# Gate projections partly moved beside the forgetting heads, in tiles of 256 columns, and the residual gate applied to the output products

## The chip, the cores and the metric

One Trainium2 chip, all 8 NeuronCores. Each core runs the same program on two of the 16 blocks of 128 tokens as its own (block c and block c + 8) and computes keys and values of all 2048 tokens itself. The metric is the device time in microseconds of the slowest core. TensorE is called PE in the profile, VectorE DVE, ScalarE ACT, GpSimd POOL, and SyncE SP (its queue issues every DMA).

## The reference

One decoder layer: h = adaLN(RMSNorm(x); c); one projection of h whose columns are split into a sliding-window branch, a forgetting branch and two merge gates; an output projection; a final RMSNorm. Cut to what matters here:

```python
ada = c @ w_ada + b_ada
shift, scale, gate = jnp.split(ada, 3, axis=-1)
h = rms_norm(x, g_norm) * (1.0 + scale) + shift
qa, ka, va, za, qb, kb, vb, fb, zb, ga, gb = split_cols(h @ w_in, IN_SPLITS)
att_a = sliding_window_gqa_sinks(rope(qa), rope(ka), va, sinks)   # 8 query heads, window 128
att_b = forgetting_attention(qb, kb, vb, cumsum(log_sigmoid(fb + b_f)))  # 8 heads, all 2048 keys
y_a = (att_a * silu(za)) @ w_o_swa
y_b = (att_b * silu(zb)) @ w_o_fox
merged = sigmoid(ga) * y_a + sigmoid(gb) * y_b
x = x + gate[:, None, :] * (merged @ w_out)
return rms_norm(x, g_final)
```

Everything is fp32. Shapes: d_model 1024, 2048 tokens, head size 64, ga and gb 1024 columns each.

## The kernel before

Every fp32 product is made of parts: a high part (rounded to fp32r) and a low part (the rest), and three matmuls hi x hi, hi x lo, lo x hi (`three`, lines 873 to 877). Weights come in units of 512 KB: SP loads a unit into one of three `raw` buffers (line 630), ScalarE writes its high part (line 1212), VectorE and POOL write one half each of its low part (line 577). `wd_hi`/`wd_lo` hold two units.

The first stage (to about 250 us) makes keys and values of all tokens and stores them in HBM. The change does not touch it. The second stage is one list of steps that `second_stage()` writes out by hand; each engine walks through that list and does its own part of every step in that order, so the order of the list is the order of each engine's queue, SP's and POOL's too. Semaphores with constant counts order the engines against each other. An engine that waits in a step does nothing of later steps.

The steps in question:

- `piece` (PE): half a unit of a tile's projection, own tokens: before, 2 blocks x 3 matmuls of 512 columns. Four tiles (qb, qa, za, zb) come first, then four gate tiles g0 to g3 of 512 columns: 16 units, 32 pieces, of 6 matmuls each. `tile_out` (ACT, line 1349) copies a finished gate tile to `g_st`, SP stores it to HBM (line 743); `load_gates` (line 739) brings all of them back near the end. After a unit's second piece stands `split` of the unit two further on (high part on ACT, low halves on DVE and POOL, and SP's next load).
- `score` (PE, then maximum on DVE, lines 1711/1715), `exp` (ACT, line 1393), `turn_p` (PE transposes four 128x128 blocks of probabilities, ACT copies them, line 1403, DVE writes the low part, line 1720), `value` (PE, lines 1142/1146 forgetting, 1136 sliding). A sliding head has one score, turn and value; a forgetting head has six of each (0 to 5).
- `inverse` (DVE: 1/denominator; POOL scales z with it), `head_out` (the value bank is read and its two rows of parts added), `gate_heads` (two heads times silu(z): PE turn, DVE product, POOL parts).
- `load_k`, `load_v`: SP loads a forgetting head's keys (1.5 MB) and values (1 MB) into one of two buffers; `load_k(h)` waits for the last score of head h-2, `load_v(h)` for its last value.

Order before: all eight sliding heads, each beside 4 (head 0: 3 and 2) of the 32 gate pieces; then the forgetting heads, where between turn g and value g stand two other turns (`if len(waiting) > 2: value()`), turns rotate over three PSUM banks and four buffers of turned probabilities (in `h_own`, free once the gate products are done), and the scores of head i+1 are issued in rounds 0 to 3 of head i. Around forgetting head 7 the output products `y` of the sliding branch begin; then `y` of the forgetting branch, `merge`, `turn_m`, the 8 units of w_out (`out`), `residual`, `roots`, `normalize`.

In `head_out` of a forgetting head ACT reads the value bank twice (lines 1413 and 1417, 512 columns each) and frees it; POOL adds (line 844), then adds the pairs into `att` (line 850). In a sliding head ACT copies one half and DVE adds the other (line 1745) and frees the bank. The first value of the next head waits for `value_free`.

`weigh` (DVE, line 1782) multiplies each raw unit of w_out, 128x1024, with the residual gate `c_row` before ACT makes its high part. `residual` (DVE, line 1796) adds x to the output products, once for block 0 (1024 columns), twice for block 1 (512 each).

```python
    for i in range(NH, last):
        if i + 2 <= last:
            order.append(("load_k", i + 2 - NH))
        turn(i, 0)
        order.extend([("exp", i, 4), ("score", i + 1, 0), ("score", i + 1, 1), ("exp", i, 5)])
        turn(i, 1)
```

## Time and profile before

| what | value |
| --- | --- |
| median of 3 runs | 528.85 us (528.28 to 529.11) |
| the profiled execution's own time | 527.15 us |
| its span on core 4, the slowest | 525.3 us (8 cores: 515.3 to 525.3) |
| PE busy | 458.3 us, 87% of the span |
| DVE, ACT, POOL busy | 358.7, 253.5, 179.1 us |
| DMA | 101.12 MB, mean 192 GB/s |

The profile shows one execution on the slowest core. A busy PE is not a PE at its peak: matmuls overlap, so the distance from one start to the next is the price of one, not its duration. PEclk is the granted clock of TensorE as a share of its full 2.4 GHz. What stands in brackets behind a row is the engine's idle time before it and what ended it; "issue" means that no work of another engine ended it.

### The profile page before, as it was taken

To read this page: it belongs to the slowest core of one execution; us is meant where nothing else is said; L and a number is where in the kernel's file an instruction comes from. 1 tells how busy PE (TensorE), PEld (TensorE's weight loads), DVE (VectorE), ACT (ScalarE), POOL (GpSimd) and SP (SyncE) were. 2 spreads that over 40 slices of the span, in tenths; PEclk is the share of its full clock that TensorE was granted. 3 is DMA by queue.
4 is the path that set the end of the run, shared out by engine and by line. 5 is a ranking of instruction groups with operands and counts; after the bars stand their busy time and mean duration, and the time that the engine had idled before them with its cause. 6 is when DMAs were issued, how large, how long until landed. Compare 5 with 4: busy or idle time off the path is not lost.

```text
span 525.3 us, 7601 instructions; the slowest of 8 cores (515.3 to 525.3 us)
## 1 busy us (share of the span) xinstructions
PE 458.3 (87%) x2626; PEld 383.2 (73%) x2630; DVE 358.7 (68%) x677; ACT 253.5 (48%) x481; POOL 179.1 (34%) x190
## 2 busy tenths in 40 slices
PE   2256699999999999999889999999967999999892
PEld 0135698999898989999667777767745767787662
DVE  1998776747777768764496545545665888747984
ACT  2223542515150514331554766565575988884432
POOL 3143431111111110231246745665412533258353
PEclk9977889999999999999989999999997999999998
DMA  7997459584668576544634453886788888823731
GB/s 210 315 329 240 148 153 224 134 256 129 179 182 258 148 217 168 154 117 111 189 132 153 139 166 115 226 249 209 239 205 250 282 248 283 304 80 121 245 116 80
DMA packets 54032, 101.12 MB, mean 192 GB/s; under 512 B 5781, under 2 KB 37973, under 8 KB 50134
## 3 DMA queue, kind: packets, MB, share of 16 engines
q1 hardware_dynamic: 53994, 100.63, 63.8%
q8 instruction: 21, 0.34, 0.3%
q14 instruction: 17, 0.14, 0.1%
HBM read 76.35 MB, written 24.26 MB: 192 GB/s over the span
## 4 chain that ended last, share of the span: by engine, by line
PE 53%; DVE 19%; DMA 9%; ACT 7%; issue 6%; POOL 3%; SPq 1%; ACTq 0%; DVEq 0%; POOLq 0%
PE ps L875 11%; PE ps L877 11%; PE ps L876 11%; PE ps L902 6%; DMA raw<-in_w_units 4%; DMA xt<-in_x_t 4%; DVE ada_w L1511 3%; DVE acc L1463 3%; PE ps L1121 3%; PE ps L903 3%; PE ps L1142 2%; ACT p L1393 2%; PE ps L1103 1%; ACT wd_hi L1212 1%; ACT h_own L1403 1%
## 5 line engine op out<-in xcount | busy, mean ns | idle before, releaser
L577 POOL TENSOR_TENSOR wd_lo<-raw,wd_hi 128x512 fp32r<-128x512 f32 (+1 forms) x44 | 71.7, 1630 | 73.3 <-ACT wd_hi L1212 72.5
L902 PE MATMUL ps<-h_ring,wk_hi 128*128 128x512 f32 x224 | 79.3, 397 | 2.2 <-DVE k_sum L1496 2.2
L806 POOL TENSOR_TENSOR k_lo<-k_sum,k_hi 128x256 fp32r<-128x256 f32 x32 | 23.4, 737 | 149.5 <-ACT k_hi L1247 149.5
L577 DVE TENSOR_TENSOR wd_lo<-raw,wd_hi 128x512 fp32r<-128x512 f32 x42 | 35.5, 847 | 47.8 <-ACT wd_hi L1212 47.5
L1212 ACT ACTIVATE wd_hi<-raw 128x1024 fp32r<-128x1024 f32 x44 | 46.3, 1056 | 44.2 <-PE ps L877 30.5
L875 PE MATMUL ps<-wv_hi,h_ring 128*128 128x264 f32 (+1 forms) x224 | 64.1, 286 | 0.7 <-DVE v_st L1506 0.7
L876 PE MATMUL ps<-wv_lo,h_ring 128*128 128x264 f32 (+1 forms) x224 | 63.2, 282 | 0.0
L877 PE MATMUL ps<-wv_hi,h_ring 128*128 128x264 f32 (+1 forms) x224 | 63.2, 282 | 0.0
L903 PE MATMUL ps<-h_ring,wk_lo 128*128 128x256 f32 x224 | 62.7, 280 | 0.0
L1247 ACT ACTIVATE k_hi<-k_sum 128x256 fp32r<-128x256 f32 x32 | 13.4, 417 | 101.4 <-DMA k_lo_rows<-k_lo 55.8
L875 PE MATMUL ps<-wd_hi,h_own 128*128 128x512 f32 (+1 forms) x144 | 58.1, 404 | 4.2 <-DVE wd_lo L577 3.5
L877 PE MATMUL ps<-wd_hi,h_own 128*128 128x512 f32 (+1 forms) x144 | 55.6, 386 | 0.0
L876 PE MATMUL ps<-wd_lo,h_own 128*128 128x512 f32 (+1 forms) x144 | 55.5, 385 | 0.0
L902 PEld LDWEIGHTS ps<-h_ring,wk_hi 128*128 128x128 f32 x224 | 42.0, 187 | 11.7 <-DVE k_sum L1496 2.5
L875 PEld LDWEIGHTS ps<-wv_hi,h_ring 128*128 128x128 f32 x224 | 42.2, 188 | 1.1 <-DVE v_st L1506 0.9
L1720 DVE TENSOR_TENSOR h_own<-ps,h_own 128x512 fp32r<-128x512 f32 x48 | 32.8, 687 | 14.5 <-ACT h_own L1403 14.3
L903 PEld LDWEIGHTS ps<-h_ring,wk_lo 128*128 128x128 f32 x224 | 42.3, 189 | 0.0
L1496 DVE TENSOR_REDUCE k_sum<-ps 128x256 f32<-128x512 f32 x32 | 21.6, 690 | 30.2 <-PE ps L903 29.4
L876 PEld LDWEIGHTS ps<-wv_lo,h_ring 128*128 128x128 f32 x224 | 42.2, 188 | 0.0
L877 PEld LDWEIGHTS ps<-wv_hi,h_ring 128*128 128x128 f32 x224 | 42.1, 188 | 0.0
L1121 PE MATMUL ps<-ident,p 128*128 128x128 f32 x224 | 34.2, 276 | 2.8 <-DVE h_own L1720 2.1
L1711 DVE TENSOR_REDUCE part_max<-ps 128x1 f32<-128x512 f32 x48 | 31.4, 682 | 7.5 <-PE ps L1106 7.0
(246 smaller groups left out, 1100.6 us busy)
## 6 DMA issues: line engine op xcount, KB each, us to landing
raw<-in_w_units SPq DMA_DIRECT2D x62, 512.0 KB, 5.0
ada_w<-in_ada_t SPq DMA_DIRECT2D x8, 1025.0 KB, 13.3
xt<-in_x_t SPq DMA_DIRECT2D x8, 1024.0 KB, 8.7
k_hi_twice<-k_hi SPq DMA_DIRECT2D x128, 64.0 KB, 2.4
v_parts<-v_st SPq DMA_DIRECT2D x16, 512.0 KB, 3.9
kA<-k_hi_twice SPq DMA_DIRECT2D x8, 1024.0 KB
v<-v_parts SPq DMA_DIRECT2D x8, 1024.0 KB, 7.0
k_lo_rows<-k_lo SPq DMA_DIRECT2D x32, 128.0 KB, 2.5
```

What stands on the lines that cost most here:

```text
L577: engine.tensor_tensor(lo[:, cols], raw_of(u)[:, cols], f32(hi[:, cols]), ALU.subtract).then_inc(done, 1)
L806: gp.tensor_tensor(k_lo[:, idx % 2, :], k_sum[:, idx % 2, :], f32(k_hi[:, idx % 2, :]), ALU.subtract).then_inc(k_lo_ready, 1)
L875: nc.tensor.matmul(o, hi, w_hi, start=begin, stop=False)
L876: nc.tensor.matmul(o, hi, w_lo, start=False, stop=False)
L877: return nc.tensor.matmul(o, lo, w_hi, start=False, stop=end)
L902: nc.tensor.matmul(o, wk_hi[:, k, cols], h[:, k, :], start=(k == 0), stop=False)
L903: return nc.tensor.matmul(o[:, 0:PT_], wk_lo[:, k, cols], h[:, k, 0:PT_], start=False, stop=(k == KT - 1))
L1121: last = nc.tensor.transpose(ps[:, turn_bank[key], s * P:(s + 1) * P], p[:, i % 2, a:a + P], ident[:])
L1212: nc.scalar.activation(unit_parts(u)[0], raw_of(u), ACT.Copy).then_inc(unit_hi, 1)
L1496: nc.vector.tensor_reduce(k_sum[:, idx % 2, :], src, AX.X, ALU.add).then_inc(k_summed, 1)
L1711: last = nc.vector.reduce_max(part_max[:, r, c:c + 1], bank, AX.X)
L1720: nc.vector.tensor_tensor(pt_of(n)[:, :, 1, :], ps[:, turn_bank[key], :].rearrange("p (s t) -> p s t", s=4), f32(pt_of(n)[:, :, 0, :]), AL ...
```

## The change

Gate tiles become eight of 256 columns with two units of 512 KB each; a piece (half a unit) is 2 groups of contraction x 2 blocks x 3 matmuls of 256 columns, 12 in all, into one PSUM bank (TILE0) that all gate tiles share. Sliding heads stay first, with 14 pieces beside and behind them; 18 stand beside forgetting heads 0 to 5, three each. `h_own` therefore stays in use: turned probabilities have two buffers (`pt`), turns two banks, and one turn instead of two stands between a turn and its value. Scores of head i+1 are spread over rounds 0 to 5. Sliding heads keep their probabilities in `kva`. `head_out` becomes one reduction on DVE that adds the pairs of rows straight from the bank into `head_rows` and frees the bank, a copy of 64x256 on ACT, one addition of 64x256 on POOL. `weigh` goes; `residual` multiplies the products with `c_row` before it adds x. (`beside_head` names a count of pieces per forgetting head; `side` is None for every head, as the heads follow each other.) Cut to its core:

```diff
-TILES = ("qb", "qa", "za", "zb", "g0", "g1", "g2", "g3")
+TILES = ("qb", "qa", "za", "zb")
+GATE_TILES = tuple(f"g{i}" for i in range(8))
...
+    def value():
+        i, g = waiting.pop(0)
+        kind, h = HEADS[i]
+        order.append(("value", i, g))
+        if g == GROUPS[kind] - 1:
+            order.append(("head_out", i))
+            if h % 2:
+                due.append(4 * kind + h // 2)
     def turn(i, g):
         order.append(("turn_p", i, g))
         waiting.append((i, g))
-        if len(waiting) > 2:
+        if len(waiting) > 1:
             value()
+    f0 = AT[FOX, 0]
+    order.extend([("score", 0, 0), ("exp", 0, 0)])
+    piece(2)
+    order.extend([("score", 1, 0), ("load_k", 0)])
+    for i in range(f0 - 1):
+        turn(i, 0)
+        order.extend([("inverse", i), ("exp", i + 1, 0)])
+        piece(1 + (i % 2 == 0))
+        if i == 1:
+            order.append(("load_v", 0))
+        elif i == 4:
+            order.append(("load_k", 1))
+        if i + 2 < f0:
+            order.append(("score", i + 2, 0))
+        gate()
+    order.extend([("score", f0, c) for c in range(3)])
+    order.extend([("exp", f0, 0), ("score", f0, 3)])
+    turn(f0 - 1, 0)
+    order.extend([("inverse", f0 - 1), ("exp", f0, 1), ("score", f0, 4), ("score", f0, 5)])
+    piece(1)
+    gate()
+    order.extend([("exp", f0, 2), ("exp", f0, 3)])
+    last = AT[FOX, NH - 1]
+    beside_head = (3, 3, 3, 3, 3, 3, 0)
+    for f, count in enumerate(beside_head):
+        i, n = AT[FOX, f], AT[FOX, f + 1]
+        side = i + 1 if n > i + 1 else None
+        share = [count > 3, count > 0, count > 2, count > 4, count > 1]
+        if f + 2 < NH:
+            order.append(("load_k", f + 2))
+        turn(i, 0)
...
+        order.extend([("exp", i, 4), ("score", n, 0)])
+        piece(share[0])
+        turn(i, 1)
+        order.extend([("load_v", f + 1), ("exp", i, 5), ("score", n, 1)])
...
+        piece(share[1])
+        turn(i, 2)
+        order.extend([("score", n, 2), ("exp", n, 0), ("inverse", i)])
+        piece(share[2])
+        turn(i, 3)
+        gate()
+        order.extend([("score", n, 3), ("exp", n, 1)])
+        if f >= NH - 2 - 1:
+            order.append(("split", U_OA + f - (NH - 3)))
+        turn(i, 4)
+        order.append(("score", n, 4))
+        piece(share[3])
+        turn(i, 5)
+        order.append(("score", n, 5))
...
+        order.append(("exp", n, 2))
+        piece(share[4])
+        order.append(("exp", n, 3))
...
-    order.extend([("y", 1, 0, 0), ("y", 1, 0, 1), ("gate_heads", last // 2), ("weigh", 0), ("split", U_OB + 3)])
+    order.extend([("y", 1, 0, 0), ("y", 1, 0, 1), ("gate_heads", due.pop(0)), ("split", U_OB + 3)])
...
-    heads_from, fox_from = turn_no["turn_p", 0, 0], turn_no["turn_p", NH, 0]
-    turn_bank = {x: (TURN, VALUE)[n % 2] if n < heads_from else TURN if n < fox_from else (TURN, TILE0, TILE0 + 1)[(n - fox_from) % 3]
-                 for x, n in turn_no.items()}
+    heads_from = turn_no["turn_p", 0, 0]
+    turn_bank = {x: (TURN, VALUE)[n % 2] if n < heads_from else (TURN, TILE0 + 1)[(n - heads_from) % 2] for x, n in turn_no.items()}
...
-    tile_bank = [TILE0, V_BANK, TILE0, V_BANK, TILE0, V_BANK, TILE0, TILE0]
+    tile_bank = [TILE0, V_BANK, TILE0, V_BANK] + [TILE0] * len(GATE_TILES)
...
@@ def pt_of(n) @@
-            if n < NH:
-                return pt[:, n % 2]
-            k = 2 * ((n - NH) % 4)
-            return h_own[:, k:k + 2, :].rearrange("p k (s a t) -> p (k s) a t", s=2, a=2)
+            return pt[:, n % 2]
...
@@ gpsimd, head_out @@
-                        gp.wait_ge(value_free, i + 1)
-                        if kind == FOX:
-                            nc.gpsimd.tensor_tensor(moved[mine, :], g_st[mine, 0, :], moved[mine, :], ALU.add).then_inc(rows_added, 1)
...
+                        gp.wait_ge(moved_ready, i + 1)
...
+                        nc.gpsimd.tensor_tensor(att[mine, kind, :], head_rows[mine, :], moved[mine, :], ALU.add).then_inc(att_ready, 1)
@@ tensor, piece @@
+                            for kq in (k, k + 1):
+                                cols = slice(kk * CH + (kq - k) * PT_, kk * CH + (kq - k + 1) * PT_)
+                                for b in range(2):
+                                    last = three(ps[:, tile_bank[d], b * PT_:(b + 1) * PT_], h_own[:, kq, b * P:(b + 1) * P], h_own[:, kq, PT_ + b * P:PT_ + (b + 1) * P],
+                                                 wd_of(0, u)[:, cols], wd_of(1, u)[:, cols], kq == 0 and b == 0, kq == KT - 1 and b == 1)
@@ scalar, head_out @@
+                        act.wait_ge(value_free, i + 1)
...
-                        nc.scalar.activation(moved[mine, :], ps[other, VALUE, :], ACT.Copy).then_inc(moved_ready, 1)
-                        if kind == FOX:
...
-                            nc.scalar.activation(g_st[mine, 0, :], ps[mine, VALUE, :], ACT.Copy).then_inc(value_free, 1)
+                        nc.scalar.activation(moved[mine, :], head_rows[other, :], ACT.Copy).then_inc(moved_ready, 1)
@@ vector, head_out @@
+                        dv.wait_ge(used_p, value_no["value", i, GROUPS[kind] - 1] + 1)
...
+                        nc.vector.tensor_reduce(head_rows[:].rearrange("p (b t) -> p b t", b=2), ps[:, VALUE, :].rearrange("p (b a t) -> p b t a", b=2, a=2),
+                                                AX.X, ALU.add).then_inc(value_free, 1)
@@ vector, weigh and residual @@
-                        nc.vector.tensor_tensor(raw_of(u), raw_of(u), c_row[:, 0:D], ALU.mult).then_inc(weighed, 1)
...
-                            nc.vector.tensor_tensor(res[:, b, cols], out_products[:, cols], x_own[:, b, cols], ALU.add).then_inc(res_ready, 1)
+                            step_(nc.vector.tensor_tensor(res[:, b, cols], out_products[:, cols], c_row[:, cols], ALU.mult))
+                            nc.vector.tensor_tensor(res[:, b, cols], res[:, b, cols], x_own[:, b, cols], ALU.add).then_inc(res_ready, 1)
```

## Rows read from the trace of the kernel before

**Rows 1.** Stages: length; busy us of PE, PEld, DVE, ACT, POOL; PEclk; DMA share; GB/s

```profile
309.93:379.74 69.81, 67.94 (x314) 52.26 (x316) 39.14 (x75) 41.93 (x85) 39.77 (x45) 1.00 0.70 205
379.74:456.45 76.71, 66.54 (x380) 49.23 (x378) 58.85 (x124) 60.44 (x139) 23.85 (x36) 0.96 0.84 263
456.45:515.90 59.45, 55.34 (x258) 43.06 (x258) 42.55 (x51) 31.79 (x44) 30.73 (x24) 1.00 0.38 131
396.50:400.90 4.40, 4.33 (x15) 3.45 (x16) 2.07 (x4) 0.91 (x2) 0.00 (x0) 0.50 0.94 266
401.00:451.10 50.10, 47.55 (x282) 35.37 (x281) 43.01 (x91) 45.19 (x105) 18.49 (x26) 1.00 0.84 275
```

**Rows 2.** Timeline at head 2's first score: start, us, engine, line; wait in brackets

```profile
396.57 0.76 PE L1103 MATMUL ps<-kA,qA_fox 128*128 128x512 f32 x1 [6.24 <-issue]
```

**Rows 3.** Timeline of one forgetting head

```profile
443.38 0.60 ACT L1403 ACTIVATE h_own<-ps 128x512 fp32r<-128x512 f32 x1 [0.18 <-PE ps L1121]
...
443.64 0.39 PE L1103 MATMUL ps<-kA,qA_fox 128*128 128x512 f32 x1
...
444.01 0.69 DVE L1720 TENSOR_TENSOR h_own<-ps,h_own 128x512 fp32r<-128x512 f32 x1 [0.16 <-ACT h_own L1403]
...
444.11 0.60 PE L1121 MATMUL ps<-ident,p 128*128 128x128 f32 x4
...
444.46 0.71 PE L1142 MATMUL ps<-h_own,v 128*128 128x512 f32 x2
...
444.74 0.60 ACT L1403 ACTIVATE h_own<-ps 128x512 fp32r<-128x512 f32 x1 [0.77 <-PE ps L1121]
...
445.01 0.60 PE L1121 MATMUL ps<-ident,p 128*128 128x128 f32 x4
...
445.53 0.69 ACT L1393 ACTIVATE p<-ps,neg_m 128x512 f32<-128x512 f32 x1 [0.19 <-DVE neg_m L1715]
...
446.45 0.63 PE L1121 MATMUL ps<-ident,p 128*128 128x128 f32 x4 [0.37 <-DVE h_own L1720]
...
447.83 0.71 ACT L1393 ACTIVATE p<-ps,neg_m 128x512 f32<-128x512 f32 x1
...
448.49 0.71 ACT L1393 ACTIVATE p<-ps,neg_m 128x512 f32<-128x512 f32 x1
...
448.81 0.72 PE L1146 MATMUL ps<-h_own,v 128*128 128x256 f32 x4
...
449.37 0.39 PE L1103 MATMUL ps<-kA,qA_fox 128*128 128x512 f32 x1
...
450.42 0.59 ACT L1417 ACTIVATE g_st<-ps 64x512 f32<-64x512 f32 x1
...
451.06 0.73 PE L1142 MATMUL ps<-h_own,v 128*128 128x512 f32 x2
```

**Rows 4.** Timeline of TensorE in the sliding stage

```profile
309.93 0.47 PE L1090 MATMUL ps<-wkA,qA_swa 128*128 128x256 f32 x1
...
311.27 0.50 PE L875 MATMUL ps<-wd_hi,h_own 128*128 128x512 f32 x1
...
332.67 0.40 PE L875 MATMUL ps<-wd_hi,h_own 128*128 128x512 f32 x1
...
335.46 0.60 PE L1121 MATMUL ps<-ident,p 128*128 128x128 f32 x4
```

**Rows 5.** Groups by line, whole span: busy us, mean ns, idle before and releaser

```profile
L1212 ACT ACTIVATE wd_hi<-raw 128x1024 fp32r<-128x1024 f32 x44 | 46.3, 1056 | 44.2 <-PE ps L877 30.5 <-DMA raw<-in_w_units 7.4 <-DVE raw L1782 6.3
...
L577 DVE TENSOR_TENSOR wd_lo<-raw,wd_hi 128x512 fp32r<-128x512 f32 x42 | 35.5, 847 | 47.8 <-ACT wd_hi L1212 47.5
...
L1711 DVE TENSOR_REDUCE part_max<-ps 128x1 f32<-128x512 f32 x48 | 31.4, 682 | 7.5 <-PE ps L1106 7.0 <-PE ps L1104 0.5
...
L1782 DVE TENSOR_TENSOR raw<-raw,c_row 128x1024 f32<-128x1024 f32 x8 | 10.4, 1295 | 2.0 <-DMA raw<-in_w_units 1.9
```

**Rows 6.** Waits in the tail: us in total, times, longest

```profile
PE ps L875 <- POOL az_lo L867: 1.2, 1, 1.2
```

More of the change, by code:

```diff
@@ L123, in tile_steps @@
     def tile_steps(d):
-        return [[("piece", d, u, kk)] + ([("tile_out", d)] if (u, kk) == (3, 1) else [])
-                + ([("split", U_TILE + 4 * d + u + WD)] if kk and 4 * d + u + WD < 4 * len(TILES) else [])
-                for u in range(4) for kk in range(2)]
+        units = units_of(d)
+        return [[("piece", d, n, kk)] + ([("tile_out", d)] if (u, kk) == (units[-1], 1) else [])
+                + ([("split", u + WD)] if kk and u + WD < U_OA else [])
+                for n, u in enumerate(units) for kk in range(2)]
     beside = {
@@ L134, in second_stage @@
     }
-    for d in range(4):
+    for d in range(len(TILES)):
         for n, g in enumerate(tile_steps(d)):
@@ L190, in turn, with gate @@
         waiting.append((i, g))
[L191 removed]
+        if len(waiting) > 1:
             value()
[L194 to L212 removed]
+    def gate():
+        if due:
+            order.append(("gate_heads", due.pop(0)))
@@ L214, in second_stage @@
             order.extend([("fetch", u) for u in LATE_FETCH])
-        turn(i, 4)
-        order.append(("exp", i + 1, 2))
-        turn(i, 5)
-        order.append(("exp", i + 1, 3))
     turn(last, 0)
@@ L252, in second_stage @@
     order.extend([("residual", 0), ("residual", 1), ("roots",), ("normalize",)])
-    assert not pieces
+    assert not pieces and not due and not waiting
     return order
@@ L807, in _ @@
                 for step, *what in order:
+                    key = (step, *what)
                     if step == "split":
```

256 lines of the change are left out of this document (115 added, 141 removed).

## The prediction

> **What bounds the kernel now.** I read busy times by stage first. The change reaches three stages: the sliding heads, from the first sliding score at 309.93 to the first turn of forgetting head 0 at 379.74 (69.8 us); the forgetting heads, from there to the first turn of head 7 at 456.45 (76.7 us); and the tail to 515.90 [rows 1]. TensorE is busy 67.9 of 69.8 us in the first: the gate pieces fill it. Work that moves out of it takes its time along, so what the change can win must come from idle time of TensorE elsewhere. In the second stage that idle time is of two kinds. One wait of 6.24 us stands before the scores of head 2, and after it TensorE's granted clock is 0.50 (its level of 1.2 GHz) until 400.9 [rows 1, 2]; no work of another engine ends it, and what those scores still lack is the keys of head 2, loaded in a crowd with head 1's values and head 3's keys. The rest is a small repeated loss per head: heads come every 10.00 us (turns 0 at 446.45 and 456.45), and the turn at 446.45 and the value product at 451.06 start late behind ScalarE [rows 1, 3].
>
> **Prices.** A piece of today is six matmuls of 512 columns: two take 332.67 to 335.46, so 1.40 us each [rows 4]. A new piece has twelve of 256. Of equal columns, two of 512 take 444.46 to 445.01 = 0.55 and four of 256 take 448.81 to 449.37 = 0.56 [rows 3]: 0.03 more for a piece. I take 1.45, bounds 1.40 and 1.50; for 32 pieces +1.6 us (0 to +3.2).
> The Trainium skill has a rule against this step (Perfetto Trace Analysis, Matmuls: larger matmuls are more efficient than smaller ones), and its page "TensorE: Matmul & The Clock Gate", Back-to-back issue gap, gives 2.5 ns of fixed gap per isolated matmul; by that the 192 extra ones would be an estimated 0.5 us. The sum doesn't use it.
> A turn holds TensorE 0.36 us (444.11 to 444.46), a value product 0.55, a forgetting score 0.47 (443.64 to 444.11). From a turn's start its copy begins at +0.63 (444.11, 444.74), the low part on VectorE 0.63 after the copy (443.38, 444.01), lasting 0.69: the value product can follow 1.96 us after its turn. An exp releases the turn behind it at +0.92 (445.53, 446.45); exps follow each other every 0.66 (447.83, 448.49) [rows 3]. A unit's high part is 1.06 on ScalarE, its low half 0.85 and a maximum 0.68 on VectorE [rows 5]. Walking the queues of the kernel before from turn 5 at 445.01 with these gives the next value 0 at +6.1; it starts at +6.05 (451.06) [rows 3].
>
> **Sliding stage, with 14 pieces instead of 32.** A sliding head without pieces holds TensorE 2.4 us (turn, value, a score of 1.34 [rows 4], half a gate turn); with two pieces 5.4, with one 3.9. But the one-piece head now has a longer chain elsewhere: turn, copy, low part, then the new reduction of the previous head's rows on VectorE (0.69 as the low part, which reads as many columns; bounds 0.60 and 0.85), its copy on ScalarE (0.35; bounds 0.30 and 0.60, half and all of a copy of 512 columns), then the exp: 4.2 us. In the last round a piece begins a new tile while the one bank of the gate tiles is not yet copied out, its copy waiting behind the exp: +2.4. Sum: opening 5.8, three two-piece rounds 15.8, three one-piece rounds 12.9, the last round with the first forgetting scores 8.4, and 8.0 from turn 7 to turn 0 of forgetting head 0 (the 14th piece, its unit's high part and the maximum of score 5 stand before exp 2). That is 50.9 instead of 69.8: -18.9, where 18 pieces are 25.2.
>
> **Forgetting stage, with 18 pieces more.** Work of TensorE per head: 6 x (0.36 + 0.55) + 6 x 0.49 + gate 0.1 = 8.5, with three pieces 12.9. Today 1.5 us of stall come on top of 8.5. The new order adds four waits; times are from turn 5 of the head before.
> First, score 5 moves from the middle of a head into its last round: copy 5 to 1.2, low part to 1.9, maximum to 2.5, its negation, exp 2 at 2.7; so turn 0 comes at 3.65 instead of 1.44. Work covers it until 2.85: 0.8 lost.
> Second, value 0 waits for the value bank, which VectorE now reads, behind the low part of turn 0: copy 4.3 to 4.9, low part to 5.5, reduction to 6.2, value 0 at 6.25, against work until 5.45: 0.8 lost. Where a unit's high part (3.4 to 4.45) stands before exp 3, all of that is later and value 0 comes at 7.05: 1.6 lost.
> Third, where a unit ends in round 2, its high part (12.6 to 13.65) and low half (to 14.5) stand before copy and low part of turn 3 (to 15.2). Turns have two banks now, and the gate turn took the other: turn 4 waits from 14.0 to 15.25.
> Fourth, at a lag of one turn instead of two, a value has 1.96 us to wait and 1.4 us of other work where a round has no piece: 0.2 to 0.5 per head.
> A head whose unit ends in round 1 so takes 14.7, one whose unit ends in round 2 takes 16.9. Head 0 from its turn 0: 12.3; heads 1 to 4: 14.7 + 16.9 + 14.7 + 16.9; head 5, which splits an output unit too: 15.0; head 6, without pieces but with the same: 14.2; to turn 0 of head 7: 3.7; the tile copies on ScalarE, four of 0.6, half absorbed: 1.2. Sum 109.6 against 76.7: +32.9.
> The wait for keys is gone in this: the keys of head 2 are asked for at the start of head 0 and needed 15 us later, with 3.3 MB due in that time, below the 263 GB/s that the stage moves now [rows 1]. In SP's queue load_v stands behind its predecessor's last split and its value bank is free a round before, so it holds back no weights. POOL loses 1.3 us of addition per forgetting head and gains 1.6 x 1.5 of low halves; it has 24 of 77 us busy [rows 1].
>
> **Tail.** The eight weighings leave VectorE (8 x 1.3 [rows 5]). TensorE's gaps behind them among the out products are some 1.8 us in all; bounds 0 and 3. POOL's addition in head_out goes, and with it the 1.2 us wait on az_lo [rows 6]. Against this the residual gate's products stand in the last chain: reads of 1024 and twice 512 columns before the additions, 0.69 for the last half and 1.3 of queue from block 0: +2.0 (0.7 to 2.7). Head 7 opens about as now. Tail: -1.0.
>
> **Sum.** -18.9 + 32.9 - 1.0 = +13.0 on the profiled execution's 527.15: 540.2. The median of the runs is 528.85, 1.7 above it: 542. Its own range is 533 to 549: most of the +13 is some forty stalls of 0.2 to 1.6 us, each walked.
>
> **Rivals.**
> (a) Faster: ScalarE and VectorE find their time beside the pieces, no new stall stands out, and the key wait goes. Then the two stages are today's 146.5, less the 6.7 by which their 76.7 exceed seven heads of 10.0, plus 1.6 for the pieces: 141.4; with the tail -6.1 in all, so 523. It decides at value 0: where turn 0 follows turn 5 within 2.9 us and value 0 follows turn 0 within 1.9, this holds. For it: VectorE is busy 59 and ScalarE 60 of 77 us [rows 1], and with the pieces both would be under 70% of the longer stage. Against it: at 446.45 and 451.06 TensorE waits already, at a lag of two. 0.17.
> The Trainium skill states this rival as a strategy (Perfetto Trace Analysis, Optimization Strategy: where the most-contended engine changes over a kernel's regimes, interleaving them may help); here TensorE is the busiest in both.
> (b) The key wait stays, as the stage also carries nine gate units of 0.5 MB: +6.7, so 549. 0.12.
> (c) The clock: many short waits let TensorE fall to 0.50 as after 396.5, where 4.3 us of work would have been 2.2; two or three such stretches are +5: 547. Against it: from 401 to 451 TensorE waits in every head and the clock is 1.00 [rows 1]. 0.07.
> (d) Gains and stalls cancel: 0.04.
> The forecast itself: 0.60.
>
> **Numbers.** A measurement of this kernel can tell about 0.2%, 1.1 us, from no change. Slower: 0.60 + 0.12 + 0.07 = 0.79; same 0.04; faster 0.17. The range, 522 to 551, holds the forecast, (b), (c), (d) and the near part of (a).
>
> **What would show it.** In the changed profile: a sliding stage near 51 us; forgetting heads 14.7 and 16.9 us apart in turn; turn 0 some 3.6 after turn 5; value 0 some 2.6 after turn 0, behind VectorE's reduction; turn 4 late in every second head; no wait of 6 us for keys; out products almost without gaps; the last residual later behind the last product by 2 us. Heads of 13.5 us or less would make the prediction wrong; a wait for keys or a granted clock of 0.50 in the stage would speak for (b) or (c).

## The result, and the profile after

The changed kernel takes 555.78 us (median of 4 runs, 553.55 to 557.26), beside 528.98 us for the kernel before on the same chip: a ratio of 1.051, 95% interval 1.046 to 1.055. The forecast was 542.0 with a range of 522 to 551; slower was right, by twice what was forecast. The execution profiled after took 554.92 us, 27.8 more than the one of before. Of the kernels below, e6 to e9 ran on a chip on which the kernel before itself took 544.38 us at a lower granted clock, so their times have no ratio here and are read by their stages.

Busy times by stage, changed kernel, slowest core (columns as in [rows 1]). The first three lines are the sliding heads, the forgetting heads and the tail up to the last product; then two stretches of 6.5 us in the forgetting stage, and heads 3 and 4:

```profile
311.30:369.50 58.20, 46.58 (x290) 39.23 (x288) 31.01 (x67) 30.87 (x76) 26.05 (x37) 0.91 0.52 159
369.50:481.20 111.70, 95.22 (x603) 79.10 (x603) 69.73 (x139) 67.32 (x148) 30.50 (x39) 0.96 0.77 225
481.20:540.40 59.20, 55.63 (x254) 43.92 (x254) 30.75 (x45) 29.29 (x40) 27.57 (x21) 0.97 0.40 133
369.50:376.00 6.50, 6.48 (x26) 5.59 (x27) 3.44 (x6) 3.49 (x9) 1.78 (x2) 0.52 0.66 178
404.00:410.50 6.50, 4.77 (x25) 4.14 (x22) 3.71 (x7) 3.16 (x9) 2.24 (x2) 0.74 0.44 145
420.90:435.60 14.70, 13.36 (x91) 11.38 (x92) 9.59 (x19) 9.60 (x22) 3.08 (x4) 1.00 0.77 232
435.60:452.50 16.90, 13.73 (x94) 11.49 (x95) 10.56 (x21) 10.44 (x23) 5.90 (x7) 1.00 0.70 218
```

Against [rows 1] the sliding stage gives back 11.6 us (69.8 to 58.2) and the forgetting stage takes 35.0 more (76.7 to 111.7). TensorE was busy 67.9 of 69.8 us in the sliding stage; now it is busy 46.6 of 58.2. So that stage is no longer filled by TensorE: it has become a chain through the other engines. Of the 27.6 us by which the slowest core's span grew, 1.4 lie ahead of the first sliding score, -11.6 and +35.0 in the two stages, -0.3 in the tail up to the end of the last product, and 3.1 behind it.

**The forgetting heads.** The waits of TensorE in that stage (columns: us in total, times, longest), changed kernel:

```profile
PE ps L1161 <- ACT p L1434: 7.6, 8, 2.0
PE ps L1182 <- DVE head_rows L1778: 5.4, 6, 1.7
PE ps L1161 <- DVE pt L1753: 3.9, 4, 1.4
```

L1161 are the turns, L1182 the value products of a forgetting head, L1434 the exponentials, L1778 the reduction that frees the value bank. The first line is turn 0 behind exp 2, the second value 0 behind the reduction, the third mostly turn 4 behind the low part of turn 3, whose bank it needs, as a gate turn stands in the other one. From the timeline of head 4:

```profile
435.49 0.63 PE L1161 MATMUL ps<-ident,p 128*128 128x128 f32 x4 [0.78 <-ACT p L1434]
...
438.83 0.73 PE L1182 MATMUL ps<-pt,v 128*128 128x512 f32 x2 [1.24 <-DVE head_rows L1778]
...
447.14 0.66 PE L1161 MATMUL ps<-ident,p 128*128 128x128 f32 x4 [1.37 <-DVE pt L1753]
```

and what VectorE did ahead of the second and the third:

```profile
436.33 0.69 DVE L609 TENSOR_TENSOR wd_lo<-raw,wd_hi 128x512 fp32r<-128x512 f32 x1 [1.79 <-ACT wd_hi L1249]
437.49 0.69 DVE L1753 TENSOR_TENSOR pt<-ps,pt 128x512 fp32r<-128x512 f32 x1 [0.47 <-ACT pt L1442]
438.09 0.68 DVE L1778 TENSOR_REDUCE head_rows<-ps 128x256 f32<-128x512 f32 x1
...
445.79 0.69 DVE L609 TENSOR_TENSOR wd_lo<-raw,wd_hi 128x512 fp32r<-128x512 f32 x1 [1.66 <-ACT wd_hi L1249]
446.40 0.68 DVE L1753 TENSOR_TENSOR pt<-ps,pt 128x512 fp32r<-128x512 f32 x1
```

Value 0 starts 3.3 us after turn 0 here, and turn 4 is 1.4 us late behind a unit's low half and the low part that queues behind it. The reader should note that no engine is full: VectorE is busy 70 and ScalarE 67 of 111.7 us. It is their order that TensorE waits for.

**The sliding heads.** ScalarE, VectorE and TensorE ahead of the turn of 350.31, for which TensorE waited 2.26 us (the turn before it, here called turn i, stands at 344.27):

```profile
344.21 1.05 ACT L1249 ACTIVATE wd_hi<-raw 128x1024 fp32r<-128x1024 f32 x1
345.16 0.59 ACT L1442 ACTIVATE pt<-ps 128x512 fp32r<-128x512 f32 x1
348.71 0.41 ACT L1450 ACTIVATE moved<-head_rows 64x256 f32<-64x256 f32 x1 [2.96 <-DVE head_rows L1778]
349.14 0.47 ACT L1422 ACTIVATE kva<-ps,neg_m 128x256 f32<-128x256 f32 x1
```

```profile
345.29 0.69 DVE L609 TENSOR_TENSOR wd_lo<-raw,wd_hi 128x512 fp32r<-128x512 f32 x1 [2.39 <-ACT wd_hi L1249]
345.90 0.68 DVE L1741 TENSOR_REDUCE part_max<-ps 128x2 f32<-128x512 f32 x1
346.62 0.53 DVE L1742 TENSOR_SCALAR neg_m<-part_max,sink 128x2 f32<-128x2 f32 x1
347.07 0.41 DVE L1787 TENSOR_TENSOR az<-att,ps 128x256 f32<-128x256 f32 x1
347.40 0.68 DVE L1753 TENSOR_TENSOR pt<-ps,pt 128x512 fp32r<-128x512 f32 x1
348.00 0.68 DVE L1778 TENSOR_REDUCE head_rows<-ps 128x256 f32<-128x512 f32 x1
```

```profile
350.31 0.63 PE L1161 MATMUL ps<-ident,kva 128*128 128x128 f32 x4 [2.26 <-ACT kva L1422]
```

The reduction of head i-1 stands on VectorE behind the low half of a gate unit, the maximum of head i+1, its negation, a gate product and the low part of turn i. The copy `moved` on ScalarE waits 2.96 us for it, and the exponential of head i+1, whose maximum was ready at 347.15, stands behind that copy until 349.14.

The cores differ in this stage, from 54.9 to 58.3 us. Core 4, whose granted clock in it was 0.97:

```profile
306.62:361.53 54.91, 43.95 (x286) 36.70 (x288) 31.27 (x67) 30.91 (x76) 26.09 (x37) 0.97 0.53 170
```

**The end.** The last chain of the residual:

```profile
540.08 0.68 DVE L1826 TENSOR_TENSOR res<-ps,c_row 128x512 f32<-128x512 f32 x1
...
540.33 2.35 POOL L853 TENSOR_TENSOR gates<-res,gf_row 128x1024 f32<-128x1024 f32 x1 [6.03 <-DVE res L1827]
540.80 2.43 DVE L1827 TENSOR_TENSOR res<-res,x_own 128x512 f32<-128x512 f32 x1
...
543.15 0.68 DVE L1826 TENSOR_TENSOR res<-ps,c_row 128x512 f32<-128x512 f32 x1
...
543.86 0.69 DVE L1827 TENSOR_TENSOR res<-res,x_own 128x512 f32<-128x512 f32 x1
```

The same addition of 512 columns takes 0.69 us at 543.86 and 2.43 at 540.80, while an operation of POOL of 2.35 us runs.

### The profile page after: what moved, and what is told of

It reads as the page before. It is cut to its first block, busy times and chain, and to the rows that moved or that the text cites. A ratio compares the mean times of both kernels' runs of the same rounds, so it can differ in the third digit from the quotient of the medians.

```text
span 552.9 us, 8000 instructions; the slowest of 8 cores (543.2 to 552.9 us)
## 1 busy us (share of the span) xinstructions
PE 466.3 (84%) x2822; PEld 400.7 (72%) x2822; DVE 353.6 (64%) x680; ACT 247.8 (45%) x477; POOL 170.0 (31%) x182
## 4 chain that ended last, share of the span: by engine, by line
PE 47%; DVE 22%; ACT 10%; DMA 8%; issue 8%; SPq 2%; POOL 2%; DVEq 0%; ACTq 0%; POOLq 0%
PE ps L905 10%; PE ps L907 10%; PE ps L906 9%; PE ps L932 5%; DMA xt<-in_x_t 3%; DVE ada_w L1544 3%; PE ps L1161 3%; ACT wd_hi L1249 3%; PE ps L1182 3%; PE ps L933 2%; DMA ada_w<-in_ada_t 2%; DVE acc L1496 2%; DVE wd_lo L609 2%; DVE pt L1753 2%; ACT pt L1442 2%
## 5 line engine op out<-in xcount | busy, mean ns | idle before, releaser
L609 POOL TENSOR_TENSOR wd_lo<-raw,wd_hi 128x512 fp32r<-128x512 f32 (+1 forms) x44 | 73.3, 1667 | 96.0 <-ACT wd_hi L1249 95.5
L932 PE MATMUL ps<-h_ring,wk_hi 128*128 128x512 f32 x224 | 80.7, 402 | 2.2 <-DVE k_sum L1529 2.2
L905 PE MATMUL ps<-wd_hi,h_own 128*128 128x256 f32 (+1 forms) x208 | 69.6, 335 | 7.0 <-DVE wd_lo L609 3.6
L906 PE MATMUL ps<-wd_lo,h_own 128*128 128x256 f32 (+1 forms) x208 | 67.6, 325 | 0.0
L907 PE MATMUL ps<-wd_hi,h_own 128*128 128x256 f32 (+1 forms) x208 | 67.5, 325 | 0.0
L609 DVE TENSOR_TENSOR wd_lo<-raw,wd_hi 128x512 fp32r<-128x512 f32 x42 | 30.7, 734 | 56.9 <-ACT wd_hi L1249 56.6
L1753 DVE TENSOR_TENSOR pt<-ps,pt 128x512 fp32r<-128x512 f32 x56 | 38.5, 689 | 38.1 <-ACT pt L1442 37.6
L1284 ACT ACTIVATE k_hi<-k_sum 128x256 fp32r<-128x256 f32 x32 | 13.4, 418 | 100.2 <-DMA k_lo_rows<-k_lo 60.7
L905 PEld LDWEIGHTS ps<-wd_hi,h_own 128*128 128x128 f32 x208 | 41.5, 199 | 12.4 <-issue 3.3
L906 PEld LDWEIGHTS ps<-wd_lo,h_own 128*128 128x128 f32 x208 | 41.6, 200 | 3.0
L907 PEld LDWEIGHTS ps<-wd_hi,h_own 128*128 128x128 f32 x208 | 41.5, 199 | 2.9
L1442 ACT ACTIVATE pt<-ps 128x512 fp32r<-128x512 f32 x56 | 33.2, 595 | 23.0 <-PE ps L1161 22.2
L905 PEld LDWEIGHTS ps<-wv_hi,h_ring 128*128 128x128 f32 x224 | 42.2, 188 | 0.9 <-DVE v_st L1539 0.7
## 6 DMA issues: line engine op xcount, KB each, us to landing
ada_w<-in_ada_t SPq DMA_DIRECT2D x8, 1025.0 KB, 13.9
```

What stands on the lines that cost most here:

```text
L609: engine.tensor_tensor(lo[:, cols], raw_of(u)[:, cols], f32(hi[:, cols]), ALU.subtract).then_inc(done, 1)
L905: nc.tensor.matmul(o, hi, w_hi, start=begin, stop=False)
L906: nc.tensor.matmul(o, hi, w_lo, start=False, stop=False)
L907: return nc.tensor.matmul(o, lo, w_hi, start=False, stop=end)
L932: nc.tensor.matmul(o, wk_hi[:, k, cols], h[:, k, :], start=(k == 0), stop=False)
L1442: nc.scalar.activation(pt_of(n)[:, :, 0, :], ps[:, turn_bank[key], :].rearrange("p (s t) -> p s t", s=4), ACT.Copy).then_inc(turn_act, 1)
```

## The experiments

My theory after the result: the miss lies in the order of the queues of ScalarE and VectorE, in the sliding stage above all, and the loss itself in the order and the buffers of the rebuilt heads. Rivals: the split or the transfers come late, the narrow pieces are dear, the residual's chain is dear. Stage lengths and head lengths given below are medians over the eight cores, worked out from the traces as [rows 1] were cut; a head's length is from its turn 0 to the next head's. Before: sliding 68.3, heads 0 to 6 9.5, 15.1, 10.2, 9.8, 10.0, 9.6, 10.0. After: sliding 57.5, heads 17.0, 14.7, 16.9, 14.7, 16.9, 15.1, 13.7. In the diffs, lines are shortened to what they do.

### e1: the residual gate back on the units

```diff
-  res = out_products * c_row;  res = res + x_own
+  weigh: raw(u) = raw(u) * c_row, ahead of each w_out unit's split
+  res = out_products + x_own
```

> The changed kernel with one part undone: the residual gate multiplies the w_out units again, and the residual is one addition. My theory: the two ways cost about the same. From the last product to the end 12.9 us falls to about 9.7, and the out products' stretch, 23.1, rises to about 25.7, so 555.8 becomes 554 to 556. Rival, the residual chain is what made the change so much dearer than forecast: 550 to 552. A second rival, the weighing is dearer in the new order since it stands in the queue of VectorE: 557 to 559.

Measured: 557.08 us, ratio 1.052 (1.049 to 1.055), against 1.051 for the changed kernel. The stretch of the out products goes from 23.5 to 26.9 us, the one behind the last product from 12.5 to 9.4. So the two ways cost the same within the interval: what the freed VectorE gives, the longer last chain takes. The residual is not the miss.

### e2: the sliding exponential ahead of head_out

```diff
-  turn(i, 0)                      # turn_p, value i-1, head_out i-1
-  ("inverse", i), ("exp", i + 1, 0)
+  ("turn_p", i, 0), ("exp", i + 1, 0)
+  value()                         # value i-1, head_out i-1
+  ("inverse", i)
```

> The changed kernel with one edit in the sliding rounds: the exponential of head i+1 is issued ahead of head_out of head i-1, so on ScalarE it no longer stands behind the copy moved, which waits for the reduction of the value bank, which waits on VectorE behind a maximum and the low part of a turn. My theory: the turn's waits of 2.05, 0.85, 0.97 and 2.64 us (6.5 together) shrink to 1 or 2 in sum; the sliding stage goes from 58.2 to 52 to 54 and the time from 555.8 to 550 to 552. Rival, the late thing is the split of the gate units (weights) or the transfers behind it: sliding stage 57 to 58, time 555 to 556.

Measured: 547.84 us, ratio 1.037 (1.034 to 1.040), 8 us less. Its two stages on the slowest core:

```profile
313.10:362.70 49.60, 43.76 (x291) 36.70 (x288) 31.70 (x67) 31.32 (x76) 26.12 (x37) 0.97 0.57 187
362.70:472.50 109.80, 92.70 (x603) 77.07 (x603) 69.64 (x139) 67.41 (x148) 30.48 (x39) 0.98 0.75 228
```

and ScalarE around its seventh turn:

```profile
347.05 0.48 ACT L1425 ACTIVATE kva<-ps,neg_m 128x256 f32<-128x256 f32 x1 [0.43 <-DVE neg_m L1745]
...
348.28 0.42 ACT L1453 ACTIVATE moved<-head_rows 64x256 f32<-64x256 f32 x1
```

The sliding stage falls to 48.6 (median), more than expected; the forgetting heads keep their lengths to 0.1. The exponential now waits for its own maximum alone, and `moved` finds its rows ready. Nothing about the units or their transfers was changed, so these were not what was late. The gain is larger than the 6.5 us of waits named: the granted clock of the stage, on the slowest core of each run, rises from 0.91 to 0.97 as well.

### e3: the last score ahead of turn 5

```diff
-  ("score", n, 4), piece(share[3]), turn(i, 5), ("score", n, 5)
+  ("score", n, 4), ("score", n, 5), piece(share[3]), turn(i, 5)
```

> The changed kernel with the sixth score chunk of the next forgetting head issued ahead of the sixth turn instead of behind it, so that the maximum and the exponential that the next head's turn 0 waits for are ready about 1.5 us earlier. My theory (the wait of turn 0 is the chain score, maximum, exponential of chunk 2): 1.2 to 1.6 us less in each of 7 heads, forgetting stage from 111.7 to 101 to 104, time 545 to 548. Rival, the chain of ScalarE (turn copies between the exponentials) or the exponential of chunk 3 ahead of value 0 sets the same moment: at most 0.4 us for each head, time 553 to 556.

Measured: 552.07 us, ratio 1.045 (1.040 to 1.050). Heads: 16.2, 13.8, 18.1, 13.8, 17.3, 14.4, 13.0. Five of the seven fall by 0.7 to 0.9; head 2 grows by 1.2, and so does head 4 on half of the cores. Waits of TensorE in its forgetting stage, slowest core:

```profile
PE ps L1181 <- DVE head_rows L1777: 6.6, 6, 2.2
PE ps L1160 <- DVE pt L1752: 3.7, 3, 1.4
PE ps L1160 <- ACT p L1433: 3.5, 3, 2.0
```

The wait of turn 0 is the chain I named: 7.6 us after the change, 3.5 here. But the wait for the value bank grew from 5.4 to 6.6, and the granted clock is 0.91 in head 2 where it takes 18.1 us; head 4 takes 16.5 on the four cores where it has 1.00 and 18.1 on the four where it has 0.91. So less comes back than the chain was shortened by, and the time lies between the two expectations.

### e4: all pieces back in the sliding stage

```diff
-  piece(2) ... piece(1 + (i % 2 == 0));  beside_head = (3, 3, 3, 3, 3, 3, 0)
+  piece(4) ... piece(4 - (i % 4 == 3));  beside_head = (0, 0, 0, 0, 0, 0, 0)
```

> The changed kernel with all 32 half units of 256 columns back in the sliding stage (4 ahead, 3 or 4 in each round, 1 in the last) and none beside the forgetting heads; value accumulation, banks, loads and the residual stay as changed. My theory: in the sliding stage the pieces cover the softmax chains, so 18 more pieces of 1.45 us (26.1 of work) lengthen it by only 13 to 18 us, from 58.2 to 71 to 76, while the forgetting heads fall by the full 4.35 to about 10.3 to 11.5 each, the stage from 111.7 to 76 to 84; time 533 to 543. Rival, pieces cost their own time wherever they stand: sliding 84, forgetting 85, time 555. Second rival, the new turn banks and the shorter lag make heads without pieces wait more than those with (13 us each): forgetting 95, time 551 or more.

Measured: 567.38 us, ratio 1.071 (1.068 to 1.075). My theory fell, and the second rival holds: heads without a piece still take 13.4, 13.0, 13.6, 13.2, 13.7, 13.8, 13.9 us. Waits of TensorE, in the sliding stage (first line) and in the forgetting stage:

```profile
PE ps L905 <- ACT g_st L1387: 8.4, 3, 3.8
```

```profile
PE ps L1161 <- ACT p L1434: 13.4, 7, 2.2
PE ps L1182 <- DVE pt L1753: 4.9, 7, 0.8
```

Seven waits of turn 0, up to 2.2 us each, are there with no piece beside them. So the rebuilt head loses 3.4 to 4.2 us by itself (head 1, with before's wait for keys, aside), and three pieces of 1.37 (the 24 matmuls of two take the changed kernel's TensorE from 339.01 to 341.76 at full clock) lengthen it by only 1.3 to 3.6: in the changed kernel part of the pieces hides in waits that the change made. The narrow pieces are not dear either, as two of before's took 2.79 [rows 4]. The sliding stage, at 82.7, is far longer than before's 68.3 with the same products: the one bank of the gate tiles is copied out behind exponentials, 8.4 us in three waits, and the granted clock is 0.50 behind the first of them (3.0 us of products where TensorE was busy 2.99):

```profile
356.70:359.70 3.00, 2.99 (x14) 2.99 (x15) 0.69 (x1) 0.90 (x1) 1.72 (x1) 0.50 0.26 87
```

### e6, e7, e8: what makes the bare head long

All three start from e4. e6 puts the order of scores and exponentials back as before, e7 the lag of two turns, three turn banks and the ring of four, e8 both.

```diff
 # e6
-  turn 0: S n,0 | turn 1: S n,1 | turn 2: S n,2 | turn 3: S n,3 | turn 4: S n,4 | turn 5: S n,5
+  turn 0: S n,0 n,1 | turn 1: S n,2 n,3 | turn 2: S n,4 | turn 3: S n,5 | turn 4 | turn 5
 # e7
-  if len(waiting) > 1: value();   turn banks (TURN, TILE0 + 1);        pt[:, n % 2]
+  if len(waiting) > 2: value();   turn banks (TURN, TILE0, TILE0 + 1); h_own, four slots
```

> The kernel of e4_pieces_all_in_sliding (567.4 us; forgetting heads of 13.0 to 13.9 with no piece beside them, against 9.6 to 10.2 before) with the order of scores and exponentials in the forgetting heads put back as it was before the change: two scores beside turn 0, two beside turn 1, one each beside turns 2 and 3, so that the last one stands ahead of turn 4. Lag of one turn and two turn banks stay. My theory: the wait of about 2.4 us ahead of turn 0 is this order's, so a head falls to 11.0 to 11.6, the stage from 94.4 to 78 to 82, time 551 to 555. Rival, the two turn banks and the lag of one set the length of a head and the wait only moves to another turn: 12.7 or more a head, time 563 or more.

> The kernel of e4_pieces_all_in_sliding with the other half of the head put back: value products two turns behind, three banks for the turns and the ring of four for the turned probabilities (it lies where the own rows lie, which no piece reads any more); the scores' order stays as changed. My theory: the waits of the value products and of turn 4 (0.8, 1.1, 0.3 and 0.7 us in a head) go, the wait ahead of turn 0 stays: 11.0 to 12.2 a head, time 552 to 560. Rival, the order of the scores alone is what lengthens the head: 13.0 or more, time 565 or more.

> The kernel of e4_pieces_all_in_sliding with both halves of the head put back. My theory: 9.8 to 10.3 us a head as before, stage 70 to 73, time 543 to 547, and what is left against before lies in the sliding stage (one bank for the gate tiles, 82.9 against 68.3). Rival, the new way to free the value bank (a reduction on VectorE, then a copy and an addition) holds the head at 11.5 or more by itself: time 553 or more.

Measured (beside 544.38 for the kernel before): e6 570.38, e7 582.58, e8 562.33 us. Head lengths: e6 11.6, 11.2, 11.5, 11.2, 11.5, 11.8, 12.3; e7 12.2, 13.5, 13.9, 13.5, 13.9, 14.3, 14.6; e8 10.6, 10.5, 10.8, 10.5, 10.8, 10.5, 10.8. The waits of TensorE in e6's forgetting stage:

```profile
PE ps L1181 <- DVE pt L1748: 5.1, 7, 1.3
```

and in e7's:

```profile
PE ps L1167 <- ACT p L1440: 21.3, 8, 3.3
```

The order of the scores is worth 1.6 to 2.2 us a head (1.2 to 1.9 where the granted clock is 1.00 in both): of the 13.4 us of turn 0's waits in e4, the waits view of e6 has 1.4 left. The lag and the banks are worth 0.7 to 1.5 a head once the order is right (e8). Alone they bring next to nothing: turn 0 waits longer, 21.3 us in all, and most heads of e7 run at a lower granted clock. At 1.00 they are worth something alone as well: e7 takes 12.2 us for a head 3 and 12.5 for a head 4 there, e4 13.0 and 13.4. Heads 2 and 4 of e7 on core 5:

```profile
432.85:446.76 13.91, 10.49 (x56) 8.25 (x57) 9.06 (x19) 7.90 (x20) 2.48 (x5) 0.87 0.62 193
460.61:473.09 12.48, 9.05 (x56) 7.06 (x57) 8.97 (x19) 7.90 (x20) 2.48 (x5) 1.00 0.70 219
```

In e6 the stage (81.2) and five of the seven heads came out as my theory had them; most heads of e7 are as long as its rival had them; e8 lies between its two expectations. Some 0.6 to 1.1 us a head are left between e8 and before; the new way of freeing the value bank may account for them, but no run isolates it. The forgetting stages of e6, e7 and e8, slowest core each:

```profile
411.20:492.60 81.40, 70.77 (x387) 49.62 (x388) 64.09 (x132) 57.81 (x137) 16.40 (x31) 1.00 0.86 242
```

```profile
413.00:507.40 94.40, 72.76 (x383) 57.81 (x384) 63.44 (x132) 57.21 (x136) 17.33 (x31) 0.87 0.67 204
```

```profile
412.50:486.80 74.30, 65.21 (x382) 48.09 (x382) 62.29 (x130) 56.13 (x135) 15.03 (x29) 1.00 0.84 243
```

Without the long waits the mean granted clock is 1.00 here; with them it is 0.87.

### e9: before's order of scores, with the pieces

The changed kernel with the edits of e2 and e6.

> The changed kernel (18 pieces beside the forgetting heads) with two orders changed: the sliding exponential ahead of head_out, as in e2_exp_before_moved (547.8 us), and the scores of the forgetting heads in the order of before. My theory: sliding stage 48 to 50; a head with three pieces 13.0 to 14.5, since the pieces then stand where only PE work is left: stage from 108.9 to 93 to 101; time 532 to 540. Rival, the pieces cost their own 4.35 us and the waits of the lag stay: a head 14.5 to 16 , time 543 to 547.

Measured: 569.45 us (before: 544.38). The sliding stage is 48.4, the heads 16.8, 15.1, 19.4, 15.1, 19.2, 15.7, 13.0. The rival holds: beside three pieces the order that saved 2 us a bare head saves nothing. The clock is not the reason: where it is 1.00 in both, heads 1 and 3 take 15.1 us here and 14.7 in e2, head 4 17.8 and 16.9. That the pieces had already been filling that wait is the likely reading.

### e5: the residual alone, on the kernel before

```diff
-  weigh: raw(u) = raw(u) * c_row
-  res = out_products + x_own
+  res = out_products * c_row;  res = res + x_own
```

> The kernel before with the change's third part alone: no weighing of the w_out units, and the residual gate multiplied into the out products. My theory, from e1_weigh_back against the changed kernel (557.1 against 555.8; end 9.4 against 12.5, out products 26.7 against 23.5): the end grows from 9.4 to 12.5, the stretch from turn 0 of the last head to the last product shrinks by 2 to 4, so 0 to 1.5 us less than before. Rival, before has no late weights for it to free: 2 to 3 us more than before.

Measured: ratio 1.003 (0.999 to 1.006): no difference that can be told. Out products 23.5 instead of 26.8, end 12.5 instead of 9.4, as in e1.

### e10: a value load moved, on the kernel before

```diff
-  5: [("load_k", 1)]
+  5: [("load_k", 1)], 6: [("load_v", 1)]        # and no load_v(1) beside head 0's turn 1
```

> The kernel before with one transfer moved: the value rows of the second forgetting head (1 MB) are loaded in the seventh sliding round and not beside turn 1 of the first forgetting head, where they share the queue with the keys of the third head, for which TensorE waits 1.5 to 8 us in the second head (11.3 to 17.7 us, where the others take 9.6 to 10.2). My theory: with 1 MB less beside them the keys land about 4 us earlier: the second head takes 10 to 13.5 us, the time falls by 2 to 5 us, to a ratio of 0.990 to 0.996. Rival, the keys wait for the bandwidth that all eight cores share: the second head keeps its length, ratio 0.998 to 1.002.

Measured: ratio 1.001 (0.998 to 1.004); head 1 takes 15.4 us, before 15.1. The theory fell: a transfer of 1 MB less beside the keys of head 2 does not bring them sooner. The ratio is the rival's, but no run shows that the bandwidth of the other cores is the reason: what holds them in the kernel before stays open. In the kernels with the loads placed as the change has them and no piece beside the heads (e4, e6, e8, e14), head 1 takes at most 1.3 us more than its neighbours on any core.

### e11, e12, e13: the changed kernel with better orders

```diff
 # e11: e2 and
-  ("exp", n, 2), piece(share[4]), ("exp", n, 3)
+  ("exp", n, 2), ("exp", n, 3), piece(share[4])
 # e12: e11 and the edit of e3
 # e13: e12 with exp n,3 behind the piece again, and the split of that piece behind turn(n, 0)
```

> The kernel of e2_exp_before_moved (ratio 1.037) with the exponential of chunk 3 of the next head ahead of the piece, and so of the split's high half on ScalarE. My theory: in heads 0, 2 and 4 (16.9 us) value 0 waits 2.0 us and turn 4 1.35 us, in heads 1 and 3 (14.7) 0.8 and 0.1; with the exponential first, the even heads fall to 15.2 to 16.0 and the others stay within 0.3: 3 to 5 us less in all, ratio 1.028 to 1.031. Rival, the reduction that frees the value bank stands behind the low half on VectorE, not behind ScalarE's work: no head moves by over 0.3, ratio 1.036 to 1.038.

> The changed kernel with three orders changed at once: sliding exponential ahead of head_out, last score of the next head ahead of turn 5, exponential of chunk 3 ahead of the piece. My theory: the gains of the single ones add up (8.0, 3.7 and 3 to 5 us), a time of 15 to 17 us under the changed kernel's, ratio 1.018 to 1.023, still above before, since two turn banks and a lag of one remain and the pieces' cover ends there. Rival, they overlap: ratio 1.028 or more. A ratio under 1.005 would say that moving the pieces pays once the orders are right.

> e12_three_orders (ratio 1.027) with the exponential of chunk 3 back behind the piece and, instead, the split that belongs to the piece ahead of a turn 0 issued behind that turn and the reduction of the value bank. My theory: value 0 in the even heads waits 2.0 us because VectorE has the unit's low half (0.69 us, behind the high half on ScalarE) ahead of the low part of the turn and the reduction; with the split behind, that wait falls to 0.8 as in the odd heads: heads 0, 2 and 4 from 16.0 to 14.6 to 15.2, 2.5 to 4 us in all, ratio 1.019 to 1.023. Rival, value 0 waits for the bank's reduction behind other work of VectorE all the same, or the unit then comes too late for its piece: ratio 1.026 or more.

Measured: e11 544.87 us, ratio 1.034 (1.028 to 1.040), heads as in e2 to 0.2: the rival holds. e12 540.52, ratio 1.027 (1.022 to 1.031), just above what my theory gave: against the changed kernel's 1.051, e2 has 1.4 points, e3 0.6 and e12 2.4, so these two add up, and the third edit brings little. e13 539.66, ratio 1.022 (1.017 to 1.026); heads 16.1, 13.8, 16.3, 13.8, 16.0, 14.3, 13.0, no shorter than in e12 (16.2, 13.8, 17.6, 13.8, 16.0, 14.3, 12.9) but for head 2, which in e12 took 16.0 on three cores (granted clock 1.00) and 17.5 or 17.6 on the others (0.90). Its waits of TensorE in the forgetting stage:

```profile
PE ps L1190 <- DVE head_rows L1786: 4.4, 6, 1.3
PE ps L1169 <- DVE pt L1761: 3.7, 3, 1.4
PE ps L1169 <- ACT p L1442: 3.5, 3, 2.0
PE ps L1190 <- DVE pt L1761: 1.7, 3, 0.8
```

The wait of value 0 shrank by 1.0 us in all and a wait of the next value grew by 0.9: so that split costs the same on either side of the reduction. What makes heads 0, 2 and 4 longer would then be the unit itself on two busy queues, and the wait of turn 4, which no kernel with pieces beside its heads removed; no run isolates it.

### e14: all pieces in the sliding stage, with the best orders

e8 with the edit of e2.

> e8_both_of_before (all 32 pieces in the sliding stage, forgetting heads as before: 10.5 to 10.8 us a head) with the sliding exponential ahead of head_out. My theory: the exponential was late there by little, since four pieces cover it; what lengthens that stage is the one bank of the gate tiles (three waits, 8.4 us) and the half clock behind each: sliding 78 to 83, time at a ratio of 1.020 to 1.033. Rival, the late exponential cost as much there as in the changed kernel: sliding 72 to 75, ratio 1.005 to 1.017, and moving the pieces beside the forgetting heads costs more than it brings.

Measured: 536.70 us, ratio 1.016 (1.012 to 1.021), which is the rival's; sliding stage 78.2, which is my theory's; heads 10.5 to 10.8. Against e4's 82.7 with the same pieces the exponential's place is worth 4.5 us in that stage, most of it through the tile bank, whose copy stands in the same queue: its three waits fall from 8.4 to 4.4 us on the slowest core. The waits, and the stages of sliding and forgetting heads:

```profile
PE ps L909 <- ACT g_st L1391: 4.4, 3, 2.1
```

```profile
311.40:390.60 79.20, 70.92 (x507) 63.33 (x504) 37.05 (x74) 41.39 (x88) 39.22 (x44) 0.96 0.60 184
390.60:466.60 76.00, 65.40 (x383) 48.18 (x383) 62.67 (x130) 56.32 (x135) 15.08 (x29) 1.00 0.84 238
```

e13 and e14 ran on one chip and answer the question of the change itself. Means over the cores, e14 then e13: sliding stage 77.65 and 49.08, forgetting stage 75.13 and 103.54, turn 0 of head 7 to the first out product 32.53 and 36.45. Moving 18 half units takes 28.6 us out of one stage and puts 28.4 into the next, and 3.9 more into the opening of the tail (the intervals of the two ratios overlap, so the stages say more than the times). The 18 are 24.7 us of TensorE at 1.37 each. Beside the forgetting heads the pieces hide nothing net: they need the own rows and the bank that those heads had for their ring of four and their third turn bank.

## Why the prediction missed

**The bound.** That TensorE fills the sliding stage of the kernel before, and that moved work takes its time along, held. The price of a new piece, 1.45 with bounds 1.40 and 1.50, was a little high: 1.37.

**Sliding stage: the step that failed.** Forecast 50.9 us, measured 58.2 on the slowest core, 7.3 of the 13.8 missed. The step was the queue walk of a one-piece head: "turn, copy, low part, then the new reduction of the previous head's rows on VectorE (...), its copy on ScalarE (...), then the exp: 4.2 us". It left out what VectorE has ahead of the low part: the unit's low half (0.69, itself behind the high part on ScalarE), the maximum of head i+1 with its negation (0.68 and 0.53) and the gate product (0.41). So the low part began 3.1 us after its turn (344.27, 347.40), where 1.26 was walked, and the round took 6.0. On the slowest core, turn to turn, the two-piece rounds took 4.6, 7.0 and 6.2 (forecast 15.8 in all, measured 17.8), the one-piece rounds 5.5, 4.2 and 6.0 (12.9; 15.7), the last round 10.1 (8.4), and from turn 7 to head 0 9.1 (8.0). Core 4 shows the walk nearly alone: 54.9 in all, two-piece rounds 16.2, one-piece rounds 16.4, the last 8.5, then 8.2; there 3.5 of the 4.0 missed are the one-piece rounds. The other 3.3 us of the slowest core are clock and bank: it took 7.0 at a granted clock of 0.75 for the round that took 5.3 at 1.00 on core 4 (0.75 of this came back in the next round), waited 2.3 instead of 0.9 for the gate tiles' bank, and had 0.78 instead of 1.00 behind turn 7. e2 takes the chain apart and lands at 48.6, below the 50.9.

**Forgetting stage: right in mechanism and nearly in size.** Forecast +32.9, measured +35.0; as a length 109.6, measured 111.7 on the slowest core and 109.0 as the median of the cores. Heads 1 to 4 came as walked (medians 14.7, 16.9, 14.7, 16.9), turn 0 at 3.7 after turn 5 (forecast 3.65), value 0 at 3.3 after turn 0 where a unit's high part stands before exp 3 (3.4), turn 4 late by 1.4 (1.25). From turn 0 to turn 0 the forecast has 16.0 for head 0 (12.3 and the 3.65 behind turn 5); it took 17.0, and 18.2 on the slowest core, where head 2 took 18.5; on core 5, the one core whose granted clock in head 0 was 1.00, it took 16.2. One row was misread: the exp was said to release the turn of 446.45, but the row names VectorE's low part [rows 3]; the 0.92 us taken from it still fits the changed kernel, where exp 2 starts at 434.57 and turn 0 at 435.49. One cause was wrong in detail: moving exp 3 ahead of the high part (e11) or the split behind the reduction (e13) did not shorten these heads.

**What the sum could not show** is which part is to blame. e4, e6 and e8 do: the new order of scores costs a bare head about 2 us, lag and banks about 1, and the pieces then fill part of what the order left idle.

**The key wait** is gone, as forecast; rival (b) did not happen. e10 shows that I did not know its cause.

**The tail: the second step that failed.** Forecast -1.0, measured +2.8. The step was "Head 7 opens about as now": from its turn 0 to the first out product it takes 35.7 us on the slowest core, before 33.5, where with the 1.2 us of az_lo gone it should have been 32.3. Kernels with the lag of two turns and three banks, e14 and e5, take 32.5 and 33.0; e13, at the lag of one, 36.4, and e6, also at the lag of one but with before's order of scores, 35.5 on core 3 at a granted clock of 1.00; e7, at the lag of two with the new order, 32.6 on core 0. So it is the shorter lag with its banks that runs on into the tail. Among the out products 2.6 us went (forecast 1.8). The last chain grew by 3.1 (forecast 2.0, bounds 0.7 to 2.7: outside); the addition that took 2.43 us beside POOL is what the nearest rows did not have.

Sliding 7.3, forgetting 2.1, tail 3.8 and 1.4 us of a later start are 14.6, against 13.8 missed between medians; the profiled executions differ by 27.8, the medians by 26.8.

**The rivals.** (a), that the pieces hide beside the heads, is refuted: e13 and e14 find nothing hidden, with waits smaller than in the changed kernel. The Trainium skill (Perfetto Trace Analysis, Optimization Strategy) says that interleaving may help where the most-contended engine changes over a kernel; in both stages here it is TensorE, busy 71 of 79.2 us and 65.4 of 76.0 in e14. (c), the clock, happened in part, beside the forecast's own stalls: on the slowest core the clock is 0.52 from 369.5 to 376.0 and 0.74 from 404.0 to 410.5, at the start of head 0 and of head 2. Head 2 took 18.5 us on three of the eight cores (0.91 over the head) and 16.9 on the others (1.00), head 0 18.2 at 0.83 and 16.2 at 1.00. With the two stretches of the sliding stage named above that is some 5 us on the slowest core, an estimate from cores of one execution. The clock belonged into the forecast as a term, not beside it at 0.07.

## What to carry to other kernels

Before work is moved into another stage, ask which buffers that stage used to run ahead; here the banks and the ring were part of the price, beside the products' own time. Price added waits with the clock too: some cores lost 1.6 to 2.0 us in a head by it. When a queue is walked, list what stands on each engine ahead of every link of the chain, also what the round before left there. Where one engine's copy waits for another's reduction, anything with a ready input behind that copy should be issued ahead of it: one such swap gave 8 us of 556.
